# Three buffers for x, the first weights in four parts, loads between GpSimd's other work, and five order tables drawn anew

## The diff under test

- There is a third x buffer, `xb2`. Tile 0 has the scratch `DT`, and the others alternate between `xb` and `xb2`, so that x of tile t + 2 is issued when tile t is normalised. Tile 0's k and v rows stand in `hx[1]` before they are written, and not in the x buffer. SP issues x of tile 0 first, and x of tiles 1 and 2 ahead of the rest.
- The c0 group is loaded in four parts of 256 KB (as written, in bfloat16) with a semaphore each, and `PC.0.0.0` waits part by part. For that the host lays out c0, c1 and c2 by part j.
- POOL issues only `cb` and the first part, and clears four small buffers ahead of its table. The other loads and clears are words `LD.0` to `LD.11` of the table, between the others. `LD.0` waits for x of tile 0.
- All five order tables are new. Among the differences: at the start PE does `NB.0` to `NB.2` ahead of the first projection; POOL's `DK.5.1` and `L1.5` stand ahead of `E1.0`, which they stood behind in part; PE's `LR.5`, `LX.5`, `O.5` and `OC.4.0` stand ahead of `E2.0`; `WL.0` and `WL.3` stand together, and `WL.6` ahead of `WL.4`; SP's `O.4.0` stands ahead of `E1.0`.
- Counts that semaphores are waited for are adjusted to shared semaphores.

The tables, cut to these places:

```diff
 ORDER_PE = """
-NB.0:0 PC.0.0.0:1 NB.1:2 NB.2:3 PQ.0:4 PC.1.0.0:5 PC.1.0.1:6 PC.1.0.2:7 PK.0:0 PQ.1:1 PK.1:2 PQ.2:3 PC.1.0.3:5 MX:6 AT.0:7
...
-L1.5:5 E2.0:2 LR.5.2:4 E2.1:1 EU.0.0:3 LX.5.2:07 EU.0.1:6 LR.5.4:5 EU.1.0:2 LX.5.4:14 EU.1.1:0 LR.5.8:7 O.5.0:3 LX.5.8:65
-EG.0.0:2 LR.5.16:1 O.5.1:4 LX.5.16:07 EP.0.0:3 EP.0.1:6 LR.5.32:5 OC.4.0:1 EG.0.1:2 LX.5.32:40 E2.2:7 EM.0.0:3 LC1.5:5 EM.0.1:6
...
+NB.0:0 NB.1:1 NB.2:2 PQ.0:3 PC.0.0.0:4 PC.1.0.0:5 MX:6 PC.1.0.1:7 PQ.1:0 PQ.2:1 PK.0:2 PK.1:4 PC.1.0.2:6 PC.1.0.3:5 PC.0.1.0:7
...
+SB.4.0:43 DK.5.0:43 OC.3.0:6 AC.16:1 DG.5.1:2 O.4.0:7 SA.4.1:43 DK.5.1:52 O.4.1:6 SB.4.1:45 L1.5:2 OC.3.1:7 LR.5.2:0 O.5.0:2
+LX.5.2:10 LR.5.4:3 LX.5.4:45 LR.5.8:1 LX.5.8:03 OC.4.0:4 LR.5.16:5 DV.5:1 LX.5.16:03 O.5.1:5 LR.5.32:0 LX.5.32:30 E2.0:6 E2.1:2
...
 ORDER_ACT = """
...
+SB.4.1 LX.5.4 OB.4.0 LX.5.8 OB.4.1 LX.5.16 E1.0 E1.1 EN.0 EN.1 LX.5.32 E1.2 LC1.5 EU.0.0 EU.0.1 LC2.5 EP.0.0 EP.0.1 EG.0.0 EG.0.1
...
 ORDER_DVE = """
...
-CB.1.0.1 PK.0 CB.1.0.2 PK.1 MX PN.0 MY CA.1.0.3 MZ PN.1 CA.0.1.0 CA.0.1.1 CB.1.0.3 CB.0.1.0 PK.2 CA.0.1.2 CA.0.1.3 CB.0.1.1
...
+NB.0 NB.1 NB.2 MX CA.0.0.0 CB.0.0.0 CA.0.0.1 CA.0.0.2 CB.0.0.1 CA.0.0.3 CB.0.0.2 PK.0 MY CA.1.0.0 CA.1.0.1 PK.1 CB.0.0.3 CB.1.0.0
...
 ORDER_POOL = """
-NA.0 NA.1 HO.0.0 NA.2 HA.2 PK.0 PK.1 HO.0.1 MZ PK.2 NA.3 HO.0.2 NA.4 DY2.0 DY3.0 NA.5 KD.0.0 HA.3 DK.0.0 NA.6 L1.0 PK.3 PK.4
...
-PK.12 DK.4.0 NA.15 HA.8 DK.4.1 L1.4 NA.16 PK.13 PK.14 SA.3.1 ON.3.0 PK.15 WL.0 WL.1 PK.16 WL.2 WL.3 SA.4.0 ON.3.1 DY2.5 SA.4.1
-DY3.5 KD.5.0 DG.5.0 KD.5.1 WL.4 DK.5.0 WL.6 E1.0 DK.5.1 E1.1 L1.5 ON.4.0 E1.2 SA.5.0 ON.4.1 SA.5.1 DY2.6 E1.3 DY3.6 KD.6.0 DG.6.0
...
+LD.7 LD.2 LD.1 LD.5 LD.0 NA.0 NA.1 LD.4 NA.2 HO.0.0 LD.6 LD.3 LD.9 LD.8 NA.3 PK.0 PK.1 HO.0.1 HA.2 LD.10 NA.4 MZ LD.11 HO.0.2 PK.2
...
+ON.2.0 DY2.4 ON.2.1 DY3.4 DG.4.0 PK.12 DK.4.0 DK.4.1 NA.15 L1.4 PK.13 HA.8 NA.16 SA.3.0 PK.14 WL.0 WL.3 PK.15 SA.3.1 PK.16 WL.1
+KD.4.0 WL.2 KD.4.1 ON.3.0 WL.6 SA.4.0 WL.4 DY2.5 DG.5.0 DY3.5 ON.3.1 DK.5.0 SA.4.1 KD.5.0 DK.5.1 L1.5 KD.5.1 ON.4.0 ON.4.1 E1.0
...
 ORDER_SP = """
-MX PK.0 NA.3 HO.0.2 NA.4 NA.5 NA.6 CB.2.0.3 AC.0 CI.0 GI.0 CB.2.1.3 SW SK.0 SK.1 NA.7 RI.2.1 RI.2.0 SK.2 SK.3 SO CB.2.2.3 NA.8
...
-CB.8.1.3 CI.4 AC.13 O.2.0 O.2.1 CB.8.2.3 AC.14 GI.5 GI.6 UH.8 AC.15 CI.5 O.3.0 AC.16 O.3.1 E1.0 GI.7 O.4.0 O.4.1 RI.6.1 RI.6.0
...
+NA.1 NA.2 MX NA.3 PK.0 NA.4 AC.0 SW CB.2.0.3 NA.5 NA.6 SK.0 SK.1 SK.2 AC.1 CB.2.2.3 CB.2.1.3 RI.2.1 RI.2.0 RI.2.2 SK.3 GI.0
...
+O.2.1 PK.16 AC.12 CI.4 CB.8.1.3 AC.14 O.3.0 AC.13 CI.5 O.3.1 AC.15 AC.16 CB.8.2.3 O.4.0 E1.0 RI.6.1 CI.6 O.4.1 CI.7 GI.7 O.5.0
...
```

The code:

```diff
...
+        xb2 = T("xb2", [128, 1024])[:]
+
         def x_of(t):
-            return DT[:].rearrange("p a b -> p (a b)") if t == 1 else xb
+            return DT[:].rearrange("p a b -> p (a b)") if t == 0 else (xb, xb2)[t % 2]
+
+        def WC(c):
+
+            return Wab[:, 4096 * c:4096 * (c + 1)].rearrange("p (j k n) -> p j k n", j=4, k=8)
...
+        ld_xs = ld_hb[0]; ld_c0 = [ld_wo0, ld_bnd, ld_bias, ld_w["c0"]]
...
                 if u == 0:
-                    e.wait_ge(ld_w["c%d" % c], 16)
+                    if c:
+                        e.wait_ge(ld_w["c%d" % c], 16)
                     take(b)
-                    chan(b, W0("c%d" % c), xT0(0), 64).then_inc(pe_c)
+                    for q in range(4):
+                        if c == 0:
+                            e.wait_ge(ld_c0[q], 16)
+                        for k in range(8):
+                            i = e.matmul(bank[b][:, q * 64:(q + 1) * 64], lhsT=WC(c)[:, q, k, :], rhs=xT0(0)[:, k, 0:64], start=(k == 0), stop=(k == 7))
+                    i.then_inc(pe_c)
                     free[b] = (act_u, c + 1)
                     return
                 if u == 1:
-                    e.wait_ge(pool_set, 12)
+                    e.wait_ge(pool_set, 3)
                 else:
                     e.wait_ge(pool_ha, u - 1)
                 take(b)
 
                 for k in range(8):
-                    i = e.matmul(bank[b][:, 0:259], lhsT=W0("c%d" % c)[:, k, j * 128:(j + 1) * 128], rhs=XT[u % 2][:, k, :], start=(k == 0), stop=(k == 7))
+                    i = e.matmul(bank[b][:, 0:259], lhsT=WC(c)[:, j, k, :], rhs=XT[u % 2][:, k, :], start=(k == 0), stop=(k == 7))
...
+                if t:
+                    e.wait_ge(ld_x[t % 2], 16 * ((t - 1) // 2 + 1))
+                else:
+                    e.wait_ge(ld_xs, 16)
                 if t > 1:
                     e.wait_ge(pe_xT0, t - 1)
...
                 if t in (0, last):
-                    kvo = xb[0:NT, 0:128].rearrange("p (h d) -> p h d", h=2)
+                    kvb = hx[1] if t == 0 else xb
+                    kvo = kvb[0:NT, 0:128].rearrange("p (h d) -> p h d", h=2)
                     n = 0 if t == 0 else 3
-                    e.wait_ge(act_xn0, max(t + 1, 3))
+                    if t:
+                        e.wait_ge(act_xn0, t + 1)
                     e.tensor_tensor(out=kvo, in0=k2, in1=bc(r[:, 8:10], NT, 2, 64), op=ALU.mult).then_inc(dve_kvo)
                     e.wait_ge(dve_kvo, n + 1)
                     e.tensor_tensor(out=kvo, in0=kvo, in1=rep(P("gk")[0:NT, :], NT, 2, 64), op=ALU.mult).then_inc(dve_kvo)
-                    e.tensor_copy(out=xb[0:NT, 128:256], in_=bank[bk][0:NT, 128:256]).then_inc(dve_kvo)
+                    e.tensor_copy(out=kvb[0:NT, 128:256], in_=bank[bk][0:NT, 128:256]).then_inc(dve_kvo)
                 e.tensor_tensor(out=qnb[t % 2][0:NT, 512:640].rearrange("p (h d) -> p h d", h=2), in0=k2, in1=bc(r[:, 8:10], NT, 2, 64), op=ALU.mult).then_inc(dve_kv)
...
+            def block0(j):
+                e.dma_start(out=Wab[:, 1024 * j:1024 * (j + 1)], in_=wab[:, 1024 * j:1024 * (j + 1)]).then_inc(ld_c0[j], 16)
+
+            def LD(k):
+                if k < 3:
+                    if k == 0:
+                        e.wait_ge(ld_xs, 16)
+                    block0(k + 1)
+                elif k < 7:
+                    first(("c1", "c2", "q", "kv")[k - 3])
+                elif k == 7:
+                    for i in range(4):
+                        e.memset(vaug[i][:, :, 64:65], 2.0).then_inc(pool_set)
+                    e.memset(vca[:, :, :, 64:65], 2.0).then_inc(pool_set)
+                    for i in range(2):
+                        e.memset(qTg[i][:], 0.0).then_inc(pool_set)
+                    e.memset(Xtf[:], 0.0).then_inc(pool_set)
+                elif k == 8:
+                    e.wait_ge(pool_set, 12)
+                    e.dma_start(out=SB, in_=sbc_d).then_inc(ld_sbc, 16)
+                    e.dma_start(out=kTc, in_=ckt.rearrange("p (s k) -> p s k", s=4)).then_inc(ld_sk, 16)
+                    for s in range(4):
+                        e.dma_start(out=vca[:, s, :, 0:64], in_=cv[:, s * 128:(s + 1) * 128].rearrange("p (g d) -> p g d", g=2)).then_inc(ld_sk, 16)
+                elif k == 9:
+                    first("ag")
+                elif k == 10:
+                    first("bg")
+                else:
+                    e.dma_start(out=biasP_, in_=cb_d[:, 576:NCB]).then_inc(ld_bias, 16)
             e.dma_start(out=cb[:, 0:576], in_=cb_d[:, 0:576]).then_inc(ld_cb, 16)
-            for name in ("c0", "c1", "c2", "q", "kv"):
-                first(name)
-            for i in range(4):
-                e.memset(vaug[i][:, :, 64:65], 2.0).then_inc(pool_set)
-            e.memset(vca[:, :, :, 64:65], 2.0).then_inc(pool_set)
-            for i in range(2):
-                e.memset(qTg[i][:], 0.0).then_inc(pool_set)
-            e.memset(Xtf[:], 0.0).then_inc(pool_set)
+            block0(0)
+            e.memset(half[:, 0:10], -0.5).then_inc(pool_set)
+            e.memset(half[:, 10:11], 0.5).then_inc(pool_set)
             e.memset(XT[1][:, :, 0:3], 0.0).then_inc(pool_set)
             e.memset(sqq[:, :, 64:65], EPS).then_inc(pool_set)
-            e.memset(half[:, 0:10], -0.5).then_inc(pool_set)
-            e.memset(half[:, 10:11], 0.5).then_inc(pool_set)
-            e.wait_ge(pool_set, 12)
-            e.dma_start(out=SB, in_=sbc_d).then_inc(ld_sbc, 16)
-            e.dma_start(out=kTc, in_=ckt.rearrange("p (s k) -> p s k", s=4)).then_inc(ld_sk, 16)
-            for s in range(4):
-                e.dma_start(out=vca[:, s, :, 0:64], in_=cv[:, s * 128:(s + 1) * 128].rearrange("p (g d) -> p g d", g=2)).then_inc(ld_sk, 16)
-            first("ag")
-            first("bg")
-            e.dma_start(out=biasP_, in_=cb_d[:, 576:NCB]).then_inc(ld_bias, 16)
-            mine = dict(NA=NA, PK=PK, E1=E1, HO=HO, HA=HA, DY2=DY2, DY3=DY3, KD=KD, DG=DG, DK=DK, L1=L1, SA=SA, SW=SW, SK=SK, ON=ON, WL=WL, WO=WO, MZ=MZ)
+            e.wait_ge(pool_set, 4)
+            mine = dict(NA=NA, PK=PK, E1=E1, HO=HO, HA=HA, DY2=DY2, DY3=DY3, KD=KD, DG=DG, DK=DK, L1=L1, SA=SA, SW=SW, SK=SK, ON=ON, WL=WL, WO=WO, MZ=MZ, LD=LD)
             for (name, *at), _ in order(ORDER_POOL):
                 mine[name](*at)
 
...
-                if t > 1:
-                    e.wait_ge(act_xn0, t if t > 2 else 1)
```

(48 more changed lines are left out.)

305 lines of the change are left out of this document (140 added, 165 removed).

## The computation

```python
def rms_norm(x, g):
    xf = x.astype(jnp.float32)
    y = xf * lax.rsqrt(jnp.mean(xf * xf, axis=-1, keepdims=True) + EPS)
    return (y * g.astype(jnp.float32)).astype(x.dtype)
```

## Where the time went without the edit

| | us |
|---|---|
| median of three runs | 875.85 (875.53 to 878.69) |
| span of the profiled execution, slowest core (4) | 877.6 |
| spans of cores 0 to 7 | 871.6, 856.4, 849.0, 869.7, 877.6, 855.3, 846.6, 859.6 |
| PE busy on core 4 | 708.1 (81%) |
| DVE, ACT, POOL busy on core 4 | 585.7, 496.9, 225.5 |

### Profiler output for the unedited kernel

One profiled execution on the slowest core, in us unless ns is written; L12 is line 12 of the kernel. 1 busy time (PEld: TensorE's weight loads), 2 busy tenths in 40 slices (PEclk: granted clock), 3 DMA queues, 4 the chain that ended last, 5 costly groups with the idle time before them and its releaser, 6 DMA issues.

```text
span 877.6 us, 25690 instructions; the slowest of 8 cores (846.6 to 877.6 us)
## 1 busy us (share of the span) xinstructions
PE 708.1 (81%) x8524; PEld 500.5 (57%) x8611; DVE 585.7 (67%) x1336; ACT 496.9 (57%) x983; POOL 225.5 (26%) x287
## 2 busy tenths in 40 slices
PE   1366886678878888888988932999999999999986
PEld 1144554457557556656766721666666685766654
DVE  0287775978888788878988842358567468545443
ACT  3237755468776858857665823565555574545431
POOL 6031213820531151153021243024034016001100
PEclk9997887989899889989999985999999999999999
DMA  9992112481221212102038778433343322412411
GB/s 158 194 172 59 58 36 61 142 161 38 63 79 44 73 50 63 55 38 74 27 73 200 144 168 200 121 117 122 110 133 134 134 80 76 144 74 96 121 65 48
DMA packets 39829, 87.83 MB, mean 100 GB/s; under 512 B 7503, under 2 KB 12879, under 8 KB 37910
## 3 DMA queue, kind: packets, MB, share of 16 engines
q1 hardware_dynamic: 35222, 68.01, 23.8%
q0 software_dynamic: 4480, 18.18, 13.0%
HBM read 75.31 MB, written 29.04 MB: 119 GB/s over the span
## 4 chain that ended last, share of the span: by engine, by line
PE 49%; DVE 17%; issue 13%; DMA 11%; ACT 5%; POOL 2%; DVEq 1%; SPq 1%; ACTq 0%; POOLq 0%
PE psb L602 15%; PE psb L597 7%; DVE t_EA L1316 7%; PE psb L621 6%; PE psb L944 4%; DMA hd<-t_hx 4%; DMA t_Wab<-wab 4%; DMA t_EA<-hd 3%; PE psb L793 2%; DVE t_EA L1324 2%; PE psb L1009 1%; PE psb L752 1%; PE psb L808 1%; PE psb L953 1%; PE psb L813 1%
## 5 line engine op out<-in xcount | busy, mean ns | idle before, releaser
L602 PE MATMUL psb<-t_Wab,t_EA 128*128 128x512 bf16 (+3 forms) x775 | 173.6, 371 | 21.1 <-DMA t_Wab<-wab 4.8
L1316 DVE SCALAR_TENSOR_TENSOR t_EA<-psb,t_par,t_EA 128x256 f32<-128x256 f32 x288 | 136.0, 481 | 38.8 <-ACT t_EA L1076 17.7
L597 PE MATMUL psb<-t_EA,t_Wab 128*128 128x128 bf16 (+1 forms) x2272 | 134.0, 217 | 5.2 <-DVE t_gA L1365 1.5
L597 PEld LDWEIGHTS psb<-t_EA,t_Wab 128*128 128x128 bf16 x2272 | 126.1, 98 | 10.0 <-issue 7.5
L602 PEld LDWEIGHTS psb<-t_Wab,t_EA 128*128 128x128 bf16 (+1 forms) x816 | 77.6, 101 | 94.0 <-issue 27.8
L621 PE MATMUL psb<-t_EA,t_Wab 128*128 128x259 bf16 x768 | 116.2, 304 | 11.0 <-DVE t_EA L1316 3.1
L621 PEld LDWEIGHTS psb<-t_EA,t_Wab 128*128 128x128 bf16 x768 | 78.3, 108 | 38.0 <-issue 19.0
L1076 ACT ACTIVATE t_EA<-psb,t_par 128x256 f32<-128x256 f32 x96 | 45.0, 472 | 41.2 <-PE psb L621 41.0
L1657 POOL TENSOR_TENSOR t_r<-t_r,t_half 128x10 f32<-128x10 f32 (+1 forms) x17 | 34.0, 2003 | 131.0 <-DVE t_r L1331 131.0
L1083 ACT ACTIVATE t_EA<-t_EA 128x256 f32<-128x256 f32 (+1 forms) x108 | 42.1, 396 | 28.0 <-DVE t_EA L1316 11.2
L1124 ACT ACTIVATE t_EA<-psb,t_negM 128x512 bf16<-128x512 f32 (+2 forms) x72 | 45.9, 653 | 16.4 <-PE psb L679 16.0
(11 more groups left out here) (271 smaller groups left out, 1499.5 us busy)
## 6 DMA issues: line engine op xcount, KB each, us to landing
t_hx<-xp SPq DMA_DIRECT2D x32, 256.0 KB, 3.1
hd<-t_hx SPq DMA_DIRECT2D x32, 256.0 KB, 3.5
t_EA<-hd SPq DMA_DIRECT2D x16, 512.0 KB, 3.8
yp<-t_EA SPq DMA_DIRECT2D x16, 512.0 KB, 2.7
t_EA<-xp SPq DMA_DIRECT2D x15, 512.0 KB, 3.8
t_Wab<-wab POOLq DMA_DIRECT2D x6, 1024.0 KB, 30.8
rd<-t_EA SPq DMA_DIRECT2D x21, 256.0 KB, 2.2
cd<-t_EA SPq DMA_DIRECT2D x16, 256.0 KB, 2.7
```

Of the source, the lines that this page charges most:

```text
L597: i = e.matmul(bank[b][:, c * NT:(c + 1) * NT], lhsT=W[:, k, c * 128:(c + 1) * 128], rhs=xT[:, k, 0:NT], start=(k == 0), stop=(k == 7))
L602: i = e.matmul(bank[b][0:NT, 0:n], lhsT=xT[:, k, 0:NT], rhs=W[:, k, 0:n], start=(k == 0), stop=(k == 7))
L1316: e.scalar_tensor_tensor(out=yv[k % 3], in0=bank[bk][:, j:j + 256], scalar=w, in1=yv[k % 3], op0=ALU.mult, op1=ALU.add).then_inc(dve_tap)
```

## Timing with the edit

Change in run time: -3.4%.

The changed kernel takes 846.53 us (843.97 to 858.01), the kernel before 875.69 in the same comparison; the ratio is 0.9656, with a 95% interval from 0.9618 to 0.9693. By the ratio that is 30 us less, where 18 were forecast (858). The time lies inside the range given (844 to 877), but outside the likeliest case's own (850 to 868); it is that of rival (1), though not by its mechanism. One of the four runs of the changed kernel had a die at a lower clock; the ratio leaves it out.

What follows compares the result with a forecast made beforehand. The slowest core sets the time, losing at the start (full DMA engines, late q) and before layer 1 (PE waiting for a mask behind a late load). 877.6 - 6 - 13 = 858.6 us of span, forecast 858, range 844 to 877.

Steps and rivals of the forecast that it cites:

- likeliest case: Whole kernel: the start gives 6 us and the way into layer 1 13; 850 to 868 us, chance 0.46.
- rival (1): Both places give more, the start 12 us and the way into layer 1 about 20: 845 us, chance 0.14.
- The middle: From 110 to 440 us: same work, only its order new; counted as nothing, bounds 5 us either way.
- The way into layer 1: Stretch up to E2.0 and the stage behind: three table edits and moved weights give 13 us.
- The start: First 70 us: reordered loads bring q, kv and x of tile 3 sooner; 6 us gained, bounds 0 and 12.
- Rival (2): The start gives nothing, as the DMA engines are full whatever the order: 864 us, chance 0.12.
- (a): Ahead of layer 1: POOL's mask before E1.0 frees PE's 22.69 us wait; L781 at about 521.5, not 541.07.
- (d): Weights of layer 1: WL.4 and WL.6 swapped, WL.0 and WL.3 together; 2 us gained, bounds 0 and 5.
- (b): Ahead of E2.0: PE does the whole LR.5/LX.5, O.5, OC.4.0 chain, 20 us; E2.0 about 541, 2.4 us gained.
- (c): Stage behind E2.0: LR, LX and O records no longer stand there; 9 us gained, bounds 7 and 10.8.
- rival 4: Slower: hd writes stall behind WL.0 and WL.3 issued together, E2.0 17 to 25 us later: about 882, chance 0.14.
- (3): Way into layer 1 gives nothing: the hd load, behind the weights, lands later than the ladder ends; 870, chance 0.14.

Runs made afterwards that it cites:

- tables_only: Changed kernel with all POOL loads again issued ahead of its table in the old order, new tables and x buffers kept: 857.57 us, 0.9778.
- loads_only: Changed kernel with the five old order tables put back, new loads, x buffers and c0 parts kept: 882.71 us, 1.0063 to the kernel before.
- q_behind_c1_c2: Changed kernel with the weights in the old order c0, c1, c2, q, kv among the LD words: 863.5 us, 0.9817.
- c0_in_one: Changed kernel with c0 loaded in one DMA of 1 MB, PC.0.0.0 waiting for all of it: 846.37 us, 0.9642.
- mask_first: Kernel before with POOL's DK.5.1 and L1.5 moved ahead of WL.6 and E1.0: 874.81 us, 0.9952.
- weights_paired: Changed kernel with one word moved, WL.3 behind WL.2 again in place of behind WL.0: 855.28 us, 0.9756.
- new_until_unit8: Changed kernel with new tables up to the scores of tile 16 (about 470 us), old order from there on, new loads: 859.89 us, 0.979.
- new_from_unit8: Changed kernel with old tables up to the scores of tile 16, new ones from there on, new loads: 878.47 us, 1.0002.

## Looking back

### Why the prediction was right or wrong, point by point

**The step that failed is "The middle": "I count nothing; bounds 5 us either way."** It measured 18.7 us between the slowest cores and 11.9 on the mean core. The way into layer 1 fell 7 us short of its forecast; the middle's 18.7 less these 7 are the 12 us between 858 and 846.5. The sum landed as near as it did because these two misses have opposite signs. I argued that the work is the same and only its order is new, which is no reason for zero where the two busiest engines work at 268 and 271 of 330 us: DVE idled for 59 us there, and an order can shorten waits. Windows from `L1.0` to `L1.4`, core 4 before and core 1 after, show that this is where the gain lies. DVE works for 238.8 and 237.8 us, so it idles for 55.4 and 37.7: 17.7 of the 18.7 us. On core 6 the idle time falls from 47.0 to 38.2.

```profile
105.60:399.80 294.20, 236.15 (x2840) 174.23 (x2867) 238.76 (x548) 197.00 (x387) 96.00 (x102) 0.89 0.24 69
```

```profile
99.50:375.00 275.50, 227.98 (x2847) 166.75 (x2846) 237.79 (x544) 191.34 (x387) 90.76 (x99) 0.93 0.24 72
```

The largest waits of DVE from 60 to 400 us, core 4 before, then core 1 after: total, times, longest:

```profile
DVE t_EA L1316 <- ACT t_EA L1076: 8.4, 14, 1.4
DVE t_DT L1461 <- PE psb L752: 5.9, 5, 1.7
DVE t_R L1476 <- PE psb L793: 5.7, 3, 3.8
```

```profile
DVE t_R L1493 <- PE psb L805: 4.5, 6, 1.5
DVE t_WT L1530 <- PE psb L914: 4.0, 3, 1.5
DVE t_EA L1399 <- DVE t_rec L1395: 4.0, 21, 0.5
DVE t_EA L1331 <- ACT t_EA L1091: 2.8, 3, 1.8
```

They are many waits, none over 3.8 us: for ACT's first tap of a conv (8.4 to 2.8 us) and for PE's products of the delta rule (5.9 to 0.2 us for those of `DG`). That the tables make this gain, without the loads, is shown by tables_only, and loads_only shows that the loads and x buffers alone don't make it. In each of the seven kernels with the new tables up to unit 8 the stretch takes 274.3 to 279.9 us on every core, in each of the seven with the old ones 283.8 to 294.2. Which of their moves do it is open, and so is why core 4 gains 17.5 us and core 2 7.6. Moving `WO` by itself gives nothing; other moves of the middle weren't tried one by one.

**The start: the size held, its working only in part.** 6.1 us of lead at `L1.0` between the slowest cores and 8.6 on core 4, for a forecast of 6. q was at 25.6 (25 to 28 forecast) and x3 early. But kv came at 42.5 and not by 40: I had its load follow q's in the queue, and POOL issues it only at 31.75, behind the wait in `HO.0.0`. And tile 0 is normalised (`PN.0`) behind the convs of unit 1, which I had the other way round. So of the 5.1 us that I read off at 43 us about 2 were there at 56: DVE is through `PN.0` and its followers 0.4 us earlier (55.7 against 56.1) and has been busy for 19.5 us in place of 17.8. The other 4 come between there and `L1.0`, where DVE idles for 10.4 us in place of 14.3; there I had counted 1.

Against the same tables with q late the loads are worth 11 to 14 us, twice what I gave them, because the new tables with a late q are level with the old ones or behind them at `L1.0` (105 to 112 us, 103 to 107 before). Rival (2), that full engines make the order of loads worthless, is excluded by q_behind_c1_c2. The section of the Trainium skill that the prediction names there, "Issuing engines are not separate DMA queues", has the DMAs of all issuing engines run on the same 16 engines and interleave. The engines are as full as before (share 0.97 from 0 to 44 us), and the order is worth 14 us all the same.

The prediction also weighed a sum in which the fixed part of a DMA, about 2 us by the Trainium skill ("DMA: Bandwidth & Descriptors", "Anatomy of one DMA — SWDGE (gpsimd) path"), adds up over the four parts of c0; by that sum three DMAs fewer would give an estimated 6 us. It does not add up so here: c0_in_one has the ratio 0.9642 beside 0.9656. That the fixed part of one DMA lies beside the bytes of the next in a full queue would fit; it wasn't measured by itself.

**The way into layer 1: the terms held nearly, their sum was half.** (a) said that the mask is freed from the load, and PE is at `L1.5` at 499.91 on core 1, with 0.55 us of waiting in place of 22.69. That this is worth little by itself, since `E2.0` waits for the same load, is shown by mask_first: 4 us. With (d) it was to give 21.6 us and gave 16.4. The row of 519.63, from which I worked out 521.5, is DVE's product behind the one that the mask reads (`t_Bf`, at 519.03); by the right row the forecast would have been 0.6 us earlier still. (The stretch begins at 400 us, so the end of the middle is in it.) (b) `E2.0` was put 20 us behind `L1.5`; it is 22.5 on core 1 and 19.2 on core 4. (c) 9 us out of layer 1's stage: 9.9. (d) was the wrong way round in one half. I feared `WL.0` and `WL.3` together (rival 4) and gave the new places of the weights 2 us. The pair that costs is `WL.2` and `WL.3`, and to part it is worth 9 us (weights_paired). What the table above has as 6.1 us for the slowest cores, and 1.3 for the mean core, is 12 us of the kernel's time against the old order of the same stretch behind the new middle (new_until_unit8).

**Rivals.** (1) has the time, but not by its mechanism: the write and load of `hd` did move clear of the weights, and yet what was more than forecast was made ahead of `L1.4`, by 375 us. (3) happened on no core of the changed kernel: the load from `hd` goes out at 508.56 on core 1, 26 us behind `WL.4` (482.32), and its first tile lands 4.1 us later. (4) did not happen in the changed kernel: while `WL.0` and `WL.3` are on their way no write to `hd` takes more than 5.3 us on any core. It happens when the old order runs ahead of the new one (new_from_unit8), and there it eats the gain whole.

### What to carry to other kernels

Where two engines share the work at four fifths busy, a new order can find something in waits of a few us or less, here 12 of 289 us on the mean core, so a redrawn table isn't costed at nothing: mark one step per stage (`L1.u` here) and see how the distances change. Order of loads and order of work are one edit: here the loads alone lost 5 us, the tables alone gained 19, and together they gained 30. When the time is that of the slowest core, read the same steps on all cores: of the 31 us here 21 are the mean core's, and 10 are that the slowest core lost less than before. Before freeing the wait that the trace names, look at what the engine would wait for next.

### What the runs showed of the hardware

Small transfers on one queue are held up by bulk on the other: a write of 256 KB, 3.5 us in the median before, took 17 to 20 us beside 2 to 2.5 MB of weights (17.26 before, 19.66 and 18.58 in new_from_unit8, 17.68 for one of `cd` in weights_paired). The Trainium skill ("DMA: Bandwidth & Descriptors", "Queues, rings and completion order") says that an engine takes turns between its queues by packets; the long writes agree with a share of the engines, but no run here separates packets from bytes. PE's granted clock was 0.56 in the hole of the earlier trace rows, most of it at the lower of its two levels (1.2 of 2.4 GHz), where PE worked for 1.65 of 26 us, and 0.83 from 500 to 550 us on core 1 after, where it worked for 38.7 of 50.
